# Layer 1's w_in rows issued over seven down steps, and five modulation products moved behind the first step's loads

**Profiler page.** How to read it: one execution, slowest core, us unless ns; L and a number is a source line. 1 busy time by engine, 2 the same in 40 slices (tenths; PEclk the granted TensorE clock), 3 DMA queues, 4 the chain that set the end, 5 groups by cost and what they waited for, 6 DMA issues and landing times.

```text
span 1639.0 us, 29196 instructions; the slowest of 8 cores (1624.5 to 1639.0 us)
## 1 busy us (share of the span) xinstructions
PE 1510.0 (92%) x10240; PEld 885.0 (54%) x10240; DVE 1037.4 (63%) x1452; ACT 760.7 (46%) x1201; POOL 726.8 (44%) x574
## 2 busy tenths in 40 slices
PE   1388999999999999999888999999999999999998
PEld 0266777775444444444335677777444444444457
DVE  5355666657777427999115666765877732888744
ACT  3344555664666315655204555556355530555422
POOL 2274433365777445776515532337444441344301
PEclk9999999999999999999999999999999999999999
DMA  9974320007766536665583000001444442644262
GB/s 273 179 197 94 59 41 15 2 7 155 150 152 153 108 100 132 148 146 116 99 146 84 2 2 2 2 2 28 87 77 77 78 84 38 116 78 78 41 163 117
DMA packets 40077, 148.59 MB, mean 91 GB/s; under 512 B 5248, under 2 KB 5632, under 8 KB 38016
## 3 DMA queue, kind: packets, MB, share of 16 engines
q0 software_dynamic: 26112, 90.27, 32.8%
q1 hardware_dynamic: 13392, 54.10, 10.0%
q10 hardware_dynamic: 432, 2.36, 0.4%
HBM read 228.57 MB, written 8.39 MB: 145 GB/s over the span
## 4 chain that ended last, share of the span: by engine, by line
PE 72%; DVE 11%; DMA 8%; issue 4%; ACT 3%; POOL 1%; DVEq 0%; ACTq 0%; SPq 0%; POOLq 0%
PE ps L874 28%; PE ps L667 15%; PE ps L894 11%; PE ps L676 6%; DVE arena L1396 4%; PE ps L954 3%; DMA arena<-ada_w 3%; DVE arena L1399 3%; DMA arena<-w_down 3%; DMA arena<-w_in 2%; DVE arena L1398 2%; PE ps L837 1%; PE ps L801 1%; PE ps L830 1%; PE ps L662 1%
## 5 line engine op out<-in xcount | busy, mean ns | idle before, releaser
L874 PE MATMUL ps<-arena 128*128 128x512 bf16 x2784 | 604.5, 379 | 3.5 <-DVE arena L1399 3.0
L874 PEld LDWEIGHTS ps<-arena 128*128 128x128 bf16 x2784 | 271.0, 98 | 335.8 <-issue 12.5
L587 POOL TENSOR_TENSOR arena<-arena 128x1024 bf16<-128x1024 f32 x88 | 207.7, 2360 | 276.7 <-ACT arena L1156 276.7
L667 PE MATMUL ps<-arena 128*128 128x384 bf16 (+1 forms) x1792 | 302.9, 322 | 0.3 <-issue 0.3
L1396 DVE SCALAR_TENSOR_TENSOR arena<-ps,arena 128x1023 f32<-128x1023 f32 x176 | 225.0, 1279 | 92.9 <-ACT arena L1148 92.7
L1148 ACT ACTIVATE arena<-ps,arena 128x1024 f32<-128x1024 f32 x176 | 212.7, 1209 | 144.0 <-PE ps L874 143.9
L1399 DVE SCALAR_TENSOR_TENSOR arena<-ps,arena 128x1022 f32<-128x1022 f32 x176 | 224.8, 1277 | 9.4 <-issue 0.2
L667 PEld LDWEIGHTS ps<-arena 128*128 128x128 bf16 x1792 | 172.8, 100 | 89.1 <-issue 4.5
L894 PE MATMUL ps<-arena 128*128 128x512 bf16 x924 | 204.9, 383 | 10.4 <-DMA arena<-w_down 9.8
L1415 DVE SCALAR_TENSOR_TENSOR arena<-ps,arena 128x512 f32<-128x512 f32 (+2 forms) x80 | 50.7, 642 | 227.3 <-PE ps L894 165.7
L894 PEld LDWEIGHTS ps<-arena 128*128 128x128 bf16 x924 | 90.9, 99 | 121.2 <-issue 17.2
(11 more groups left out here) (174 smaller groups left out, 1848.5 us busy)
## 6 DMA issues: line engine op xcount, KB each, us to landing
arena<-w_up POOLq DMA_DIRECT2D x88, 512.0 KB, 5.2
arena<-ada_t SPq DMA_DIRECT2D x48, 512.0 KB, 3.5
arena<-w_down POOLq DMA_DIRECT2D x32, 704.0 KB, 8.4
arena<-w_in POOLq DMA_DIRECT2D x16, 644.0 KB, 26.1
arena<-ada_w SPq DMA_DIRECT2D x16, 512.0 KB, 16.4
arena<-ada_w POOLq DMA_DIRECT2D x32, 256.0 KB, 5.6
outT<-arena SPq DMA_DIRECT2D x7, 1024.0 KB, 3.9
arena<-xT SPq DMA_DIRECT2D x6, 1024.0 KB, 13.1
```

Of the source, the lines that this page charges most:

```text
L587: g_act.up(e.tensor_tensor(actb[:, j, :], Y[:, j % 2, 0, :], Y[:, j % 2, 1, :], ALU.mult))
L667: ins = e.matmul(ps[bank][:, 0:c1 - c0], hT[:, c // 2 % 2, k, 128 * (c % 2):128 * (c % 2) + 128], Win[:, k, c0:c1], start=(k == 0), stop=( ...
L874: ins = e.matmul(pair(u)[:, 512 * tb:512 * tb + 512], wu[:, J % 3, k, 128 * q:128 * q + 128], src[:, k, :], start=(k == 0), stop=(k == KC ...
```

**Starting point.**

- median of 3 runs: 1646.7 us (1642.58 to 1871.84)
- profiled execution: 1640.19 us
- its span on the slowest core: 1639.0 us
- spans of the other cores: 1624.5 to 1635.4 us
- TensorE busy (matmul): 1510.0 us, 92%
- VectorE busy: 1037.4 us, 63%
- ScalarE busy: 760.7 us, 46%
- GpSimd busy: 726.8 us, 44%
- GpSimd's DMA queue: 90.27 MB, 32.8% of 16 engines' span
- chain that ended last: TensorE 72%, VectorE 11%, DMA 8%

**Computes.**

```python
for l in range(2):
    mod = silu(c) @ ada_w[l] + ada_b[l]     # shift1, scale1, gate1, shift2, scale2, gate2
    h = rms_norm(x, norm1_g[l]) * (1 + scale1) + shift1
    proj = h @ w_in[l]                      # (2048, 1024) @ (1024, 2576)
    x = x + gate1 * (mix(proj) @ w_out[l])  # pooling, retention, gated linear attention
    h = rms_norm(x, norm2_g[l]) * (1 + scale2) + shift2
    u = conv3(h @ w_up[l])                  # 1024 -> 2 * 2816
    a, g = split(u)
    x = x + gate2 * ((silu(g) * a) @ w_down[l])   # 2816 -> 1024
return rms_norm(x, final_g)
```

**Change tried.** The five products pool_am(43) to pool_am(47) no longer stand ahead of the loop over the steps of the second down projection, but in its step 0, behind the issue of the w_down tile of step 3 and of rows 0 and 1 of w_in. The rows of w_in are issued as two in step 0 and one in each of steps 1 to 6, instead of two in each of steps 0 to 3. In steps 5 and 6 there is no w_down tile to issue and so no wait for a step of TensorE. Rows 6 and 7 stand behind pool_iter(1, -4) and pool_iter(1, -3), which remain in step 4. Nothing else is changed.

```diff
@@ pool_ffn @@
                 pool_small(e, 1)
                 e.wait_ge(p_up.sem, 88); e.wait_ge(g_act.sem, 44)
-                for i in range(43, 48):
-                    pool_am(e, i)
             if r == 3:
                 e.wait_ge(p_up.sem, 176)
             for m in range(8):
...
-                if r == 1 and m < 4:
-                    pool_win(e, 1, 2 * m)
-                    pool_win(e, 1, 2 * m + 1)
+                if r == 1 and m < 7:
+                    for k in ((0, 1), (2,), (3,), (4,), (5,), (6,), (7,))[m]:
+                        pool_win(e, 1, k)
+                if r == 1 and m == 0:
+                    for i in range(43, 48):
+                        pool_am(e, i)
                 if r == 1 and m == 4:
                     pool_iter(e, 1, -4)
                     pool_iter(e, 1, -3)
```

**Effect.** The edit saved 0.65% of the run time.

The changed kernel took 1630.84 us as median of four executions (1630.09 to 1636.04). The ratio to the kernel before is 0.9935, with a 95% interval of 0.9918 to 0.9952: 0.65% faster, beyond what the measurement leaves open and far inside 2%. By this ratio the gain is 10.7 us; the medians of the executions that it compares, 1644.6 us before and 1630.84 us after, lie 13.8 us apart.

The account below looks back on a forecast made before the run. TensorE in the second down projection, on every core's path, was bound by late w_down tiles: 1646.7 - 9.8 = 1637 us, taken as 1636 because the usual run before is a little under its median; range 1628 to 1645 us.

Parts of the forecast that it names:

- The bound and the direction: Second down projection: TensorE runs unbroken except for late w_down tiles, 9.8 us in four waits, on every core's path.
- end about 1.6 us later; nothing near waits for them: Five modulation products, moved behind the fourth step's tile issue: they end about 1.6 us later and delay nothing near.
- The remaining 6.2 us of waits go too: Later down projection steps: one tile and one row load in about 8.4 us, below a 9.6 us step, removing 6.2 us.
- The sum: Whole kernel: 1646.7 us less all 9.8 us of w_down waits gives 1637, taken as 1636 us.
- The case on the other side: Last two w_in rows wait for ScalarE's statistics, land near 860 us, stall layer 1's first products over 9.8 us: 1651 us.

**Why the prediction was right in its sum and wrong in a part.**

**The main cause.** TensorE had waited for w_down tiles that stood in GpSimd's DMA queue behind rows of w_in. Over the stretch of the second down projection, from its step 1 to its end, the mean wait of the eight cores fell from 8.3 to 1.9 us, and the stretch from 80.4 to 71.6 us. Spreading the rows alone, one between two tiles instead of two, brought it to 74.1 us; moving the products behind the loads alone to 78.0 us. So some 6.3 of 8.8 us come of the spreading and 2.4 us of the earlier tile of step 3, each to about 1 us. Where both kernels ran on the same chip, the mean span of a core fell by 10.5 us.

**The bound and the direction were right.** The prediction said that TensorE runs through this stretch but for late w_down tiles, that a step's load of one tile and one row, about 8.4 us at the queue's rate, is shorter than a step of 9.6 us, and that the stretch is on the path of every core. From step 4 on, 176 matmuls then ran without a stop on all eight cores, in 38.15 us on the five that had waited 2.0 us or less for the tile of step 4. The forecast of 1636 us stands against 1630.84 us measured. It takes 10.7 us off the median before, 1646.7 us; measured are 10.7 us by the ratio (0.65% of 1644.6 us) and 13.8 us between the medians. That the first of these agrees to a tenth is chance.

**The step that failed: the products "end about 1.6 us later; nothing near waits for them".** They ended about 9 us later, at 812.5 instead of 799.0 us, in stretches that began at 788.75 and 784.50 us (23.8 against 14.5 us in). On the eight cores they ended 22.1 to 24.2 us into the stretch. The 1.6 us counted only the issue of three loads. The fourth and fifth product need blocks that SyncE reloads once ScalarE has summed the first ones, and those reloads now shared the DMA engines with the two rows of w_in: 12.1 us to land against 3.9 us, so that the fourth product alone waited 8.74 us. And something near did wait: the tile of step 4 is issued by GpSimd behind the products, in program order. TensorE waited for it up to 3.3 us, 1.9 us on the mean of cores. With no row of w_in in step 0 and everything else as in the change, the reload took 4.1 us and no core waited for w_down at all.

The Trainium skill's page "DMA: Bandwidth & Descriptors", section "Issuing engines are not separate DMA queues", says that transfers started from different engines run on the same 16 DMA engines and interleave. The 12.1 us beside the rows and the 4.1 us without them agree.

**"The remaining 6.2 us of waits go too" was therefore too much, and a term was missing.** The sum took all 9.8 us of waits of the slowest core as the gain. On the slowest core 3.3 us were left, so 6.5 us went, and on the mean of cores 6.4 us. What made up for it was not in the sum: behind a wait TensorE often ran at the lower of its two clock levels, 1.2 GHz, for a part of a step, 11.34 us for 44 matmuls instead of 9.66 us. Windows of the changed kernel's core 3 around its one wait show it; each row has the stretch, its length, busy us and count of PE, PEld, DVE, ACT and POOL, then the granted clock, the DMA share and GB/s:

```profile
789.00:817.00 28.00, 28.00 (x131) 12.70 (x130) 4.02 (x6) 7.66 (x11) 16.70 (x15) 1.00 0.71 125
817.00:822.00 5.00, 1.67 (x12) 1.01 (x11) 0.75 (x1) 2.17 (x3) 1.07 (x2) 1.00 0.97 147
822.00:831.00 9.00, 9.00 (x35) 3.72 (x34) 0.75 (x1) 0.00 (x0) 0.00 (x0) 0.81 1.01 156
```

```profile
823.00:824.00 1.00, 1.00 (x4) 0.42 (x3) 0.00 (x0) 0.00 (x0) 0.00 (x0) 0.50 1.09 168
824.00:825.00 1.00, 1.00 (x4) 0.31 (x3) 0.00 (x0) 0.00 (x0) 0.00 (x0) 0.50 1.09 145
825.00:826.00 1.00, 1.00 (x4) 0.39 (x3) 0.00 (x0) 0.00 (x0) 0.00 (x0) 0.63 0.95 152
826.00:827.00 1.00, 1.00 (x7) 0.43 (x5) 0.00 (x0) 0.00 (x0) 0.00 (x0) 1.00 1.06 163
```

The granted clock is 1.00 up to the wait and 0.81 in the 9 us behind it: within them it is down at 0.50 for a few us, with 4 matmuls in a microsecond, and then back at 1.00. On the mean of cores 1.7 us less of slow matmuls and 0.7 us less of restarts and small gaps brought the gain of the stretch back to 8.8 us. So the sum came out near the truth by luck, through two errors of opposite sign: a wait that was left, and a cost of waits that was not counted.

The Trainium skill's page "TensorE: Matmul & The Clock Gate", section "What's actually happening", says that the clock gate follows how busy the array has been and has the two levels. The fall behind idle time agrees; the length of the wait did not decide here, as one of 2.20 us (products moved behind the loads alone, core 3) was followed by slow matmuls and one of 3.87 us (kernel before, core 3) was not. What did decide is open.

**The case on the other side did not come.** The last two rows of w_in were feared to land after the projection's end and to hold up layer 1, for a time of 1651 us. On the changed kernel's slowest core they were issued at 839.0 us, 50.3 us into the stretch (45.1 to 50.3 us on the eight cores; 44.5 us was forecast), and its DMA rate by fortieths falls to nothing near 857 us, some 6 us ahead of the first statistics product at 862.87 us. That is 68 us into the stretch where 58.5 us was forecast ("by 843"), so the margin was half of what the prediction had. No core waited for w_in there.

**What to carry to other kernels.**

Where one queue carries tiles that an engine needs soon and rows that it needs later, compare what is queued between two such tiles with the time between their uses; here one row between them fitted into a step, two did not, and issuing the first tile 13 us earlier did not make up for that. When compute on the issuing engine is moved behind loads, look up which transfers that compute itself waits for: they will share the DMA engines with what was just issued, and everything that the engine issues later waits with them. Count with each wait of TensorE the slow matmuls that may follow it as well.

**What the runs showed of the hardware.**

A 512 KB reload from SyncE's queue took 3.2 to 3.9 us beside little traffic (kernel before, eight cores), 3.8 to 5.4 us behind the issue of one w_down tile from GpSimd's queue, and 9.9 to 12.3 us behind that of the tile and two rows of w_in: 2.0 MB issued ahead in the other queue about tripled it.

On the eight cores of the kernel before, ten of the sixteen single waits of 2.2 us or more were followed by matmuls at the lower clock level, at a cost of 1.3 to 2.8 us each; six were not, one of 3.87 us among them.
